# A second expert table read in three ways: 128 tokens by products in float32r, 64 by fetched rows, 64 in plain float32 column tiles

## The chip, the core and the metric

The kernel runs on one core of a Trainium2 chip. The metric is the device time of one execution in microseconds, here the median of three. A core has a matmul engine (PE), a vector engine (DVE), an activation engine (ACT), a general engine (POOL), a sequencer that issues transfers (SP), and 16 DMA engines between the chip's memory and the on-chip buffers. Matmuls write to PSUM, which has eight banks of 128 partitions by 512 float32.

## What is computed

Two transformer blocks on 256 tokens of width 1024. The change lies in the expert layer (PEER) of the first block. Each token has 8 heads; each head picks 16 of 16384 experts, so a token has 128 slots, and a slot is an index (i, j) of 128 by 128 keys with a weight g. Cut to what matters:

```python
idx, g = ...                     # top 16 per head; g is a softmax over them
ue = u_tab[ib]                   # first table: one row of 1024 per slot
act = jax.nn.gelu(jnp.einsum("phkd,pd->phk", ue, tb))
ve = v_tab[ib]                   # second table
out = jnp.einsum("phk,phkd->pd", gb * act, ve)
```

## The kernel before

The kernel doesn't gather expert rows. It computes the activation of every expert for every token and gives the experts that a token didn't choose the weight zero. The tables are cut into 128 pieces of 128 experts (512 KB each, partition i, piece j). The **first table** (stages `early` and `inner`) gives for each piece a block of activations, 128 experts by 256 tokens, kept in `arena`. The **second table** (stage `outer`) multiplies each piece, weighed by the coefficients g * act, into the output: tokens are in two tiles of 128 (tile 0 and tile 1), the output has two halves of 512 columns, so there are four PSUM banks, 0 and 1 for tile 0, 2 and 3 for tile 1.

Precision: each float32 matrix is split into a high and a low float32r part (ACT casts, `take_high` L870; DVE subtracts, `take_low` L1754), and a product is made of three float32r products: low times high, high times low, high times high. `project_tile` (L1329) does this for one tile and one piece: two halves by three, six matmuls of 512 columns; `project_out` (L1348) does both tiles, twelve.

Weights reach the coefficients in two ways. 128 tokens of tile 0 and 16 of tile 1 (`EXTRA`) are **routed**: POOL scatters their weights with indirect DMAs into a table in memory, `routed` (L797, L805), and for each piece SP loads a slice of 128 by 144 (L694), by which DVE multiplies the activations (`weigh`, L2153). For the other 112 tokens, weights are put in place on chip: for **groups** of four tokens DVE and ACT build one-hot matrices (L2168, L2171, L1022, L1031), PE multiplies them (L1452 to L1454, four plain float32 products of 128 columns), and ACT and DVE bring the result to the activations (L1065, L2207). There are 28 groups, one behind each of 28 of the 32 pairs of pieces in `inner`.

Order in `outer`: pieces go through a ring of four slots. SP loads piece j + 4 into `raw` once DVE has split piece j; ACT and DVE split it once PE has finished the slot's former piece. For each piece ACT casts the coefficients of two pieces ahead (`coef_high_part`, L1011), DVE subtracts (`coef_low_part`, L2158), DVE weighs three ahead. The last four pieces (`HOLD`) go tile by tile, so that tile 0 is complete four half-steps before tile 1; then come the residual sum (`add_experts`, L2220, L2225), a norm (L854, L1801, L770 on POOL, L2233), transposes of the result on PE (`turn`, L1265, L1271) with ACT and DVE behind them (L889, L1774), and the value projection of the next block, `values_of_diff` (L1471).

Another stage counts as a reference for prices: in the second attention, `mix_values` (L1618, L1634) makes plain float32 products of 64 output partitions, alternately in partitions 0 to 63 and 64 to 127.

Of the kernel before, what the change touches and what calls it, by code (L numbers as in the profile page):

```python
# [70 lines left out]
EXTRA = 16  # L71
SPREAD = PARTS // EXTRA
OF_HEAD = 16 // SPREAD
ROUTED = PARTS + EXTRA
GROUPS = (SEQ - ROUTED) // 4
SLOTS = HEADS * 16
ZERO_PARTS = 18
# [125 lines left out]
def piece_v(j, it=0):  # L203

    return Piece("outer", j, it, 4)
# [28 lines left out]
def build(nc, x, w_mix, w_gate, w_out, w_query, keys, u_tab, v_tab, diff_qk, diff_v, diff_out,  # L234
# [3 lines left out]
    with ctx:  # L238
# [6 lines left out]
        routed = nc.dram_tensor("routed", (NKEYS, PARTS, ROUTED), F32, kind="Internal").ap()  # L245
        repacked = nc.dram_tensor("repacked", (PARTS, 2 * EXTRA), F32, kind="Internal").ap()
# [4 lines left out]
        h_tok = sb("h_tok", [PARTS, TB * D])  # L251
        x_parts = sb("x_parts", [PARTS, 2 * KC * SEQ], F32R)
        both = x_parts[:, :].rearrange("p (k h t) -> p k h t", h=2, k=KC)
        xh, xl = both[:, :, 0], both[:, :, 1]
        yh = sb("yh", [PARTS, 2 * SEQ], F32R)
        yl = sb("yl", [PARTS, 2 * SEQ], F32R)
# [17 lines left out]
        with ExitStack() as over_arena:  # L274
# [5 lines left out]
            over("below_held_y", 4096, F32)  # L280
# [36 lines left out]

        def w_high(p, lo=0, n=D):
# [33 lines left out]
        def activations_of(j, it=0):  # L352

            return at(arena, it * (4 * SEQ) + j * SEQ, SEQ)

        def groups_until(p):

            return min(GROUPS, max(0, (p - LEAD + 1) * GROUPS // (PAIRS - LEAD - 1)))

# [47 lines left out]
        routed_part = [h_tok[:, 512 * n:512 * n + ROUTED] for n in range(4)]  # L407
        by_spread = [h_tok[:, (8 + a) * PARTS:(9 + a) * PARTS].rearrange("p (q n) -> p q n", q=SPREAD) for a in range(2)]
        extra_weight, extra_index = (t.rearrange("p q n -> p n q") for t in (by_spread[0], by_spread[1].bitcast(U32)))
        packed_weight = params[:, 64:64 + EXTRA]  # L410
        packed_index = params[:, 64 + EXTRA:64 + 2 * EXTRA].bitcast(U32)
# [76 lines left out]
        token, token_extra = stats[:, 44:45], stats[:, 45:46]  # L488
# [18 lines left out]
        scattered_extra, packed_out, packed_in = sem("scattered_extra"), sem("packed_out"), sem("packed_in")  # L507
# [3 lines left out]
        routed_loaded = [sem(f"routed_loaded{n}") for n in range(4)]  # L511
# [33 lines left out]
        ffn_sems = [{n: sem(f"ffn{l}_{n}") for n in ("gate_half", "up_half", "conv_ready", "silu_ready", "hid_ready", "hid_high", "hid_low")} for l in range(2)]  # L545
# [53 lines left out]
        def outer_steps(eng, step):  # L599

            for j in range(5):
                step(j, 0)
            with eng.Fori(0, 28) as it:
                for j in range(5, 9):
                    step(j, it)
            for j in range(NKEYS - 11, NKEYS):
# [17 lines left out]
        def _(sp):  # L624
            def load(p, src, n=D):
# [3 lines left out]
                sp.dma_start(cols(raw, p, 0, n), src).then_inc(slot_loaded[p.slot], 16)  # L629
# [30 lines left out]
            by_place = repacked.rearrange("(q t) (a n) -> a t q n", t=EXTRA, a=2)  # L660
            for k in range(EARLY, NKEYS):
                if k == EARLY + 10:
                    sp.wait_ge(chosen_ready, ROUNDS)
                    for a in range(2):
                        sp.dma_start(by_place[a], by_spread[a][0:EXTRA]).then_inc(packed_out, 16)
                if k == EARLY + 12:
                    sp.wait_ge(packed_out, 32)
                    sp.dma_start(params[:, 64:64 + 2 * EXTRA], repacked).then_inc(packed_in, 16)
                load(piece_u(k), u_tab[k])

            def outer_step(j, it):
                if j == NKEYS - 10:
                    sp.dma_start(ffn_params, ffn_params_in).then_inc(ffn_params_loaded, 16)
# [1920 lines left out]
```

## Time and profile before

| | us |
|---|---|
| median of 3 executions | 1634.46 (1633.75 to 1635.37) |
| span of the profiled execution | 1633.6 |
| first table, second half (`inner`) | about 450 to 653 |
| second table (`outer`) | about 653 to 1004 |

The profile comes from one execution. Its span runs from the first to the last instruction; what lies around it makes up the rest of the execution's time. A matmul's record is longer than its share of PE's time, since matmuls are pipelined: the distance between two starts is what one costs. A plain float32 product stands in the trace as two records.

### The profile page before, as it was taken

What the parts mean: (1) busy time and instruction counts of PE and PEld (TensorE: products, weight loads), DVE (VectorE), ACT (ScalarE), POOL (GpSimd) and SP (SyncE); (2) the same over time, 40 slices, a digit from 0 to 9 for tenths busy, and PEclk for the clock granted to TensorE, in tenths of its full rate; (3) what the DMA queues carried; (4) which work ended last, traced back from release to release, by engine and by line L of the source; (5) the groups of instructions that cost most, each with busy time, mean ns of one, the idle gap of its engine ahead of it and who ended that gap; (6) DMA issues with size and microseconds to landing.
All of it is one profiled execution on the core that took longest, in us unless ns stands there. A gap on an engine that the chain in (4) does not pass through costs nothing.

```text
span 1633.6 us, 29015 instructions
## 1 busy us (share of the span) xinstructions
PE 1614.6 (99%) x10027; PEld 1435.7 (88%) x10027; DVE 1274.2 (78%) x2416; ACT 927.0 (57%) x1571; POOL 322.8 (20%) x193
## 2 busy tenths in 40 slices
PE   9999999999999999999999999999999999999998
PEld 8999899999988888888888887988888888788886
DVE  7888878987988887766666667778777877587777
ACT  5776655455566665555555555665555555555554
POOL 1000002878878882000000000010000000000000
PEclk9999999999999999999999999999999999999999
DMA  6766766766777775777777786445666754356663
GB/s 237 237 232 231 257 193 188 177 174 175 181 182 157 166 158 167 222 218 221 220 221 219 221 258 200 157 144 170 195 189 185 203 164 145 115 194 186 188 186 109
DMA packets 126803, 312.09 MB, mean 191 GB/s; under 512 B 35200, under 2 KB 53376, under 8 KB 126336
## 3 DMA queue, kind: packets, MB, share of 16 engines
q1 hardware_dynamic: 101664, 296.02, 59.2%
q0 software_dynamic: 23328, 9.52, 4.7%
q10 hardware_dynamic: 1728, 5.45, 1.0%
q8 instruction: 52, 0.85, 0.2%
q14 instruction: 31, 0.25, 0.0%
HBM read 298.78 MB, written 11.62 MB: 190 GB/s over the span
## 4 chain that ended last, share of the span: by engine, by line
PE 86%; issue 7%; DVE 4%; ACT 1%; DMA 1%; POOL 0%; POOLq 0%; DVEq 0%; SPq 0%; ACTq 0%
PE ps L1299 16%; PE ps L1341 10%; PE ps L1343 10%; PE ps L1345 10%; PE ps L1281 9%; PE ps L1282 9%; PE ps L1283 9%; PE ps L1301 8%; PE ps L1453 2%; PE ps L1312 1%; DVE low L1757 1%; DVE held_low L1757 0%; PE ps L1428 0%; DVE h_tok L1818 0%; DMA raw<-in_diff_v 0%
## 5 line engine op out<-in xcount | busy, mean ns | idle before, releaser
L1757 DVE TENSOR_TENSOR low<-raw,high 128x1024 fp32r<-128x1024 f32 (+1 forms) x516 | 622.3, 1211 | 125.9 <-ACT high L877 123.0
L877 ACT ACTIVATE high<-raw 128x1024 fp32r<-128x1024 f32 (+1 forms) x517 | 539.3, 1046 | 268.7 <-PE ps L1283 141.4
L1299 PE MATMUL ps<-x_parts,high 128*128 128x512 f32 x1184 | 423.0, 400 | 0.0
L1281 PE MATMUL ps<-x_parts,low 128*128 128x256 f32 x1328 | 377.9, 285 | 0.9 <-DVE x_parts L1876 0.9
L1282 PE MATMUL ps<-x_parts,high 128*128 128x256 f32 x1328 | 375.7, 283 | 0.0
L1283 PE MATMUL ps<-x_parts,high 128*128 128x256 f32 x1328 | 375.7, 283 | 0.0
L1301 PE MATMUL ps<-x_parts,low 128*128 128x256 f32 x1184 | 332.2, 281 | 0.0
L797 POOL DMA_INDIRECT routed<-h_tok,subln x128 | 258.9, 2023 | 122.9 <-DVE h_tok L2150 72.4
L1299 PEld LDWEIGHTS ps<-x_parts,high 128*128 128x128 f32 x1184 | 222.5, 188 | 52.9
L1281 PEld LDWEIGHTS ps<-x_parts,low 128*128 128x128 f32 x1328 | 254.8, 192 | 2.7 <-issue 1.1
L1282 PEld LDWEIGHTS ps<-x_parts,high 128*128 128x128 f32 x1328 | 254.8, 192 | 0.0
L1283 PEld LDWEIGHTS ps<-x_parts,high 128*128 128x128 f32 x1328 | 254.8, 192 | 0.0
L1301 PEld LDWEIGHTS ps<-x_parts,low 128*128 128x128 f32 x1184 | 223.7, 189 | 1.5
L1341 PE MATMUL ps<-high,yl 128*128 128x512 f32 x640 | 197.7, 390 | 0.0
L1343 PE MATMUL ps<-low,yh 128*128 128x512 f32 x640 | 197.3, 389 | 0.0
L1345 PE MATMUL ps<-high,yh 128*128 128x512 f32 x640 | 197.1, 389 | 0.0
L770 POOL TENSOR_TENSOR stats<-stats 128x1 f32<-128x1 f32 x14 | 7.9, 568 | 914.5 <-DVE stats L1801 914.5
L1016 ACT ACTIVATE yh<-arena 128x256 fp32r (+1 forms) x124 | 51.9, 420 | 164.1 <-PE ps L1345 163.1
L1343 PEld LDWEIGHTS ps<-low,yh 128*128 128x128 f32 x640 | 120.2, 188 | 25.4
L1345 PEld LDWEIGHTS ps<-high,yh 128*128 128x128 f32 x640 | 120.2, 188 | 25.1
L1341 PEld LDWEIGHTS ps<-high,yl 128*128 128x128 f32 x640 | 117.5, 188 | 24.2 <-issue 0.3
L1767 DVE TENSOR_TENSOR yl<-arena,yh 128x256 fp32r<-128x256 f32 x168 | 71.2, 424 | 75.8 <-ACT yh L1016 69.6
(363 smaller groups left out, 1781.7 us busy)
## 6 DMA issues: line engine op xcount, KB each, us to landing
raw<-in_u_tab SPq DMA_DIRECT2D x128, 512.0 KB
raw<-in_v_tab SPq DMA_DIRECT2D x128, 512.0 KB
raw<-in_ffn_in SPq DMA_DIRECT2D x88, 512.0 KB
raw<-in_w_mix SPq DMA_DIRECT2D x56, 512.0 KB
raw<-in_ffn_out SPq DMA_DIRECT2D x44, 512.0 KB
routed<-arena POOLq DMA_DIRECT2D x18, 512.0 KB, 4.5
h_tok<-routed SPq DMA_DIRECT2D x128, 72.0 KB, 3.3
raw<-in_w_query SPq DMA_DIRECT2D x16, 512.0 KB
```

The lines of the kernel that those rows point to most:

```text
L797: pool.indirect_dma_start(entries, bass.IndirectOffsetOnAxis(ap=slot_index[:, n:n + 1], axis=0), slot_weight[:, 0, n:n + 1], None, compute ...
L877: a.activation(w_high(p, 0, n), cols(raw, p, 0, n), ACT.Copy).then_inc(slot_high[p.slot], 1)
L1281: pe.matmul(dst, left[1], right[0], start=start, stop=False)
L1282: pe.matmul(dst, left[0], right[1], start=False, stop=False)
L1283: return pe.matmul(dst, left[0], right[0], start=False, stop=stop)
L1299: pe.matmul(bank(b).rearrange("p (h t) -> p h t", h=2), cols(high, p, k * PARTS, PARTS), both[:, k], start=(k == 0), stop=False)
L1301: ins = pe.matmul(bank(b, 0, SEQ), cols(low, p, k * PARTS, PARTS), chunk_of(xh, k), start=False, stop=(k == KC - 1))
L1341: pe.matmul(bank(2 * t + half), x_low, w_high(p, half * HALF, HALF), start=first, stop=False)
L1343: pe.matmul(bank(2 * t + half), x_high, w_low(p, half * HALF, HALF), start=False, stop=False)
L1345: ins = pe.matmul(bank(2 * t + half), x_high, w_high(p, half * HALF, HALF), start=False, stop=stop)
L1757: v.tensor_tensor(w_low(p, 0, n), cols(raw, p, 0, n), w_high(p, 0, n).bitcast(F32), ALU.subtract).then_inc(slot_low[p.slot], 1)
L1767: return v.tensor_tensor(dst, src, src_high.bitcast(F32), ALU.subtract)
```

## The change

128 tokens of tile 0 stay as they are. Tile 1 is cut in two halves of 64 tokens, and nothing of it goes through float32r splits any more.

- The **rest** (tokens 64 to 127 of tile 1): still all experts, weighed by groups, now 16 groups instead of 28. Each piece is multiplied in plain float32 from the unsplit `raw`: one product for each half of the columns, with 64 output partitions, in bank 2's upper and bank 3's lower partitions (`rest_product`). It stands one piece ahead of tile 0's products, and SP may overwrite a raw slot only behind it (`raw_read`).
- The **gathered** tokens (0 to 63 of tile 1): ACT copies their activations to `stage` eight pieces at a time and writes them to a table in memory, `acts`. POOL fetches for each token the 128 activations and the 128 rows of the second table that it chose, with indirect DMAs, and multiplies activations by weights. Two tokens a time, PE adds four products of 32 output partitions (`rows_product`), one pair behind every fourth piece from the ninth on; the window with one filled column puts each token in its row. The last two pairs come at the end.
- Bank 3 thus holds its two halves of tokens the other way round: ACT copies it, and PE brings it into order in bank 7.
- The extra scatters, their transfers and waits go; the routed table is turned round and loaded for four pieces at once; SP's and PE's loops over the second table are unrolled; the body of ACT's and DVE's loops has eight steps instead of four; one set of semaphores serves both feed-forward stages.

The diff's core:

```diff
-ROUTED = PARTS + EXTRA
-GROUPS = (SEQ - ROUTED) // 4
+GATHERED = 64
+ROUTED = PARTS
+GROUPS = (SEQ - ROUTED - GATHERED) // 4
+PAIRED = GATHERED // 2
+LATE_PAIRS = 2
...
# SP
+                if 4 <= j < NKEYS - HOLD:
+                    sp.wait_ge(raw_read, j - 3)
+                load(piece_v(j), v_tab[j])
...
+                if j >= 7 and j % 4 == 3:
+                    m = (j + 1) // 4
+                    if m < NKEYS // 4:
+                        sp.wait_ge(coef_ready, j - 3)
+                        load_routed(m)
...
# POOL
+            def gather_rows(n):
+                for t in range(2):
+                    r = PAIRED * t + PAIRED - 1 - n
+                    pool.indirect_dma_start(row_home(n, t), None, rows_of_v,
+                                            bass.IndirectOffsetOnAxis(ap=row_index[:, r:r + 1], axis=0)).then_inc(row_loaded[n % 2], 16)
...
+            for n in range(PAIRED - 2):
+                pool.wait_ge(c_ready, n + 1)
+                gather_acts(n + 2)
+                pool.wait_ge(pair_mixed, n + 1)
+                gather_rows(n + 2)
+                coefficients(n + 2)
...
# ACT
+            def stage_acts(m):
+                j_end = DUMP * (m + 1)
+                a.wait_ge(gelu_ready, j_end if j_end <= EARLY else EARLY + (j_end - EARLY) // 2)
+                if m >= 1:
+                    a.wait_ge(dumped, 16 * m)
+                a.activation(stage[:, :].rearrange("p (j t) -> p j t", j=DUMP), gathered_acts(m), ACT.Copy).then_inc(staged, 1)
...
+                if k == 2:
+                    a.wait_ge(halves_done, 1)
+                    a.activation(swapped, bank(3), ACT.Copy).then_inc(half_copied, 1)
...
# PE
+            def rest_product(j):
+                p = piece_v(j)
+                pe.wait_ge(coef_ready, j + 1)
+                pe.wait_ge(slot_loaded[p.slot], p.loads)
+                pe.matmul(bank(2)[GATHERED:PARTS, :], dense_rest(j), raw_of(p, 0, HALF), start=(j == 0), stop=(j == NKEYS - 1))
+                ins = pe.matmul(bank(3)[0:GATHERED, :], dense_rest(j), raw_of(p, HALF, HALF), start=(j == 0), stop=(j == NKEYS - 1))
...
+            def rows_product(n):
+                pe.wait_ge(c_ready, n + 1)
+                pe.wait_ge(row_loaded[n % 2], 32 * (n // 2 + 1))
+                for t in range(2):
+                    for half in range(2):
+                        lo = PAIRED * t + GATHERED * half
+                        ins = pe.matmul(bank(2 + half)[lo:lo + PAIRED, :], window(n, t), row_home(n, t)[:, half * HALF:(half + 1) * HALF],
+                                        start=(n == 0), stop=(n == PAIRED - 1))
...
+            after = {8 + 4 * n: n for n in range(PAIRED - LATE_PAIRS - 1)}
+            after[NKEYS - HOLD - 1] = PAIRED - LATE_PAIRS - 1
+            def outer_step(j):
+                if j + 1 < NKEYS - HOLD:
+                    rest_product(j + 1)
+                pe.wait_ge(coef_low, j + 1)
+                last = j == NKEYS - 1
+                ins = project_tile(piece_v(j), 0, *y_parts(j, NKEYS), 0, first=(j == 0), last=last)
...
             for j in range(NKEYS - HOLD, NKEYS):
                 if j == NKEYS - 1:
                     turn(h_tok, 2, (0, 1))
-                project_tile(piece_v(j), 1, *y_parts(j, NKEYS), 0, first=False, last=(j == NKEYS - 1))
+                rest_product(j)
+            for n in range(PAIRED - LATE_PAIRS, PAIRED):
+                rows_product(n)
...
+                    if k == 0:
+                        pe.wait_ge(half_copied, 1)
+                        pe.matmul(bank(7)[0:GATHERED, :], ident[:, GATHERED:PARTS], swapped, start=True, stop=True)
+                        pe.matmul(bank(7)[GATHERED:PARTS, :], ident[:, 0:GATHERED], swapped, start=True, stop=True).then_inc(tile_done[1], 1)
...
# DVE
+                    v.wait_ge(dumped, 16 * (NKEYS // DUMP - 1))
                     coef_low_part(0)
                     coef_low_part(1)
```

## Rows read from the trace of the kernel before

**Rows 1.** The page: span, busy time, granted clock in 40 slices.
```profile
span 1633.6 us, 29015 instructions
PE 1614.6 (99%) x10027; PEld 1435.7 (88%) x10027; DVE 1274.2 (78%) x2416; ACT 927.0 (57%) x1571; POOL 322.8 (20%) x193
...
PEclk9999999999999999999999999999999999999999
```

**Rows 2.** Stretches: us, then busy time (instructions) of each engine; clock, DMA, GB/s.
```profile
450.00:640.00 190.00, 190.00 (x1161) 168.31 (x1160) 157.24 (x262) 126.69 (x258) 146.32 (x80) 1.00 0.71 164
656.00:984.00 328.00, 328.00 (x1449) 271.69 (x1448) 225.66 (x365) 165.61 (x242) 0.00 (x0) 1.00 0.77 225
```

**Rows 3.** Groups by line (656 to 984 us: busy, mean ns), then the chain there.
```profile
L1345 PE MATMUL ps<-high,yh 128*128 128x512 f32 x484 | 148.9, 389 | 0.0
...
656.07 0.45 PE ps L1345 x2
...
699.59 0.45 PE ps L1345 x2
```

**Rows 4.** L1453 by itself, then its first group of records in the chain.
```profile
L1453 PE MATMUL ps<-h_tok x196: 270/275/275, 464.8 to 641.7; 128*128 128x128 f32 x196
L1453 PE MATMUL ps<-spare,h_tok x28: 275/275/275, 471.9 to 641.9; 128*128 128x128 f32 x28
...
464.94 0.89 PE ps L1453 x8
```

**Rows 5.** Timeline of PE around L1634 at two places: start, us, instruction.
```profile
1361.31 0.87 PE L1634 MATMUL ps<-arena 128*64 128x256 f32 x8
1362.11 0.38 PE L1281 MATMUL ps<-x_parts,low 128*128 128x256 f32 x1
...
1370.26 0.28 PE L1282 MATMUL ps<-x_parts,high 128*128 128x256 f32 x1
1370.38 0.28 PE L1283 MATMUL ps<-x_parts,high 128*128 128x256 f32 x1
1370.59 0.44 PE L1634 MATMUL ps<-arena 128*64 128x256 f32 x2
1371.39 0.39 PE L1281 MATMUL ps<-x_parts,low 128*128 128x256 f32 x1
1371.61 0.28 PE L1282 MATMUL ps<-x_parts,high 128*128 128x256 f32 x1
```

**Rows 6.** Timeline of POOL: the last indirect DMAs.
```profile
606.25 1.55 POOL L797 DMA_INDIRECT routed<-h_tok,subln  x1 [0.30 <-issue]
608.11 1.54 POOL L797 DMA_INDIRECT routed<-h_tok,subln  x1 [0.30 <-issue]
609.95 2.51 POOL L797 DMA_INDIRECT routed<-h_tok,subln  x1 [0.31 <-issue]
...
625.86 1.54 POOL L805 DMA_INDIRECT routed<-params  x1 [0.30 <-issue]
```

**Rows 7.** Stretches as in rows 2, where the DMA engines carry most.
```profile
190.00:195.00 5.00, 5.00 (x24) 4.09 (x23) 3.99 (x6) 4.22 (x5) 1.58 (x3) 1.00 0.96 362
990.00:1000.00 10.00, 10.00 (x45) 8.26 (x44) 7.34 (x13) 6.38 (x9) 0.00 (x0) 1.00 0.80 286
```

**Rows 8.** Timeline behind the second table; in brackets the wait before it.
```profile
1001.63 1.32 PE L1271 MATMUL ps<-consts,h_tok 128*128 128x128 f32 x8 [0.98 <-DVE h_tok L2233]
1002.33 1.26 ACT L889 ACTIVATE x_parts<-ps 128x512 fp32r<-128x512 f32 x2 [2.38 <-PE ps L1271]
1003.69 1.38 DVE L2225 TENSOR_TENSOR h_tok<-arena,ps 128x512 f32<-128x512 f32 x2
1007.11 1.41 DVE L2233 SCALAR_TENSOR_TENSOR h_tok<-h_tok,stats,arena 128x512 f32<-128x512 f32 x2
1008.31 0.60 PE L1271 MATMUL ps<-consts,h_tok 128*128 128x128 f32 x4
```

**Rows 9.** The DMA issues: KB each, median us from issue to landing.
```profile
arena<-h_saved SPq DMA_DIRECT2D x1, 1024.0 KB, 7.3
```

More of the change, by code:

```diff
@@ L255, in build @@
         yh = sb("yh", [PARTS, 2 * SEQ], F32R)
+        with ExitStack() as over_y:
+            stage = over_y.enter_context(nc.sbuf_tensor("stage", [PARTS, DUMP * GATHERED], F32))
         yl = sb("yl", [PARTS, 2 * SEQ], F32R)
@@ L316, in cols, with raw_of @@
             return t[:, p.slot * D + lo:p.slot * D + lo + n]
+        def raw_of(p, lo=0, n=D):
+            if p.held is not None and p.held[0] == "late":
+                return late_raw[:, p.held[1] * D + lo:p.held[1] * D + lo + n]
+            return cols(raw, p, lo, n)
         def w_high(p, lo=0, n=D):
@@ L352, in activations_of, with dense_rest, weighed_until @@
         def activations_of(j, it=0):
-            return at(arena, it * (4 * SEQ) + j * SEQ, SEQ)
+            return at(arena, it * (BODY * SEQ) + j * SEQ, PARTS)
+        def dense_rest(j):
+            return part(j * SEQ + PARTS + GATHERED, SEQ - PARTS - GATHERED)
         def groups_until(p):
             return min(GROUPS, max(0, (p - LEAD + 1) * GROUPS // (PAIRS - LEAD - 1)))
+        def weighed_until(p):
+            return sum(1 for i in range(p) if groups_until(i))
         def first_of(g):
@@ L876, in take_high @@
                     a.wait_ge(slot_done[p.slot], p.free)
-                a.activation(w_high(p, 0, n), cols(raw, p, 0, n), ACT.Copy).then_inc(slot_high[p.slot], 1)
+                a.activation(w_high(p, 0, n), raw_of(p, 0, n), ACT.Copy).then_inc(slot_high[p.slot], 1)
             def ahead(p, n=D):
@@ L984, in gelu_early @@
                 a.wait_ge(slot_done[p.slot], p.done)
-                a.activation(activations_of(k), bank(4 + k % 4, 0, SEQ), ACT.Gelu_apprx_tanh).then_inc(gelu_ready, 1)
+                a.activation(part(k * SEQ, SEQ), bank(4 + k % 4, 0, SEQ), ACT.Gelu_apprx_tanh).then_inc(gelu_ready, 1)
             for it in range(ROUNDS):
@@ L1466, in _ @@
+            pe.wait_ge(pair_weighed, weighed_until(PAIRS - 1))
+            rest_product(0)
+            for j in range(NKEYS):
+                outer_step(j)
             for j in range(NKEYS - HOLD, NKEYS):
@@ L1989, in _ @@
             link(v.tensor_reduce(token, lam_prod, AX.X, ALU.add))
-            v.tensor_scalar(token_extra, token, float(PARTS), None, ALU.add)
+            link(v.tensor_reduce(sign, perm, AX.X, ALU.add))
             mix_round(KC - 1, last=True)
@@ L2133, in _ @@
                 chain.wait()
-                chain.step(v.tensor_scalar(first_place[:, 0:32], slot_i[:, 0, heads], float(ROUTED), token, ALU.mult, ALU.add))
-                chain.step(v.tensor_scalar(first_place[:, 32:64], slot_i[:, 1, heads], float(ROUTED), token_extra, ALU.mult, ALU.add))
+                chain.step(v.tensor_scalar(first_place[:, 0:32], slot_j[:, 0, heads], float(ROUTED), token, ALU.mult, ALU.add))
                 v.wait_ge(exp_ready, it + 1)
@@ L2178, in _ @@
                     one_hots(0)
[L2179 removed]
                     one_hots(1)
+                    v.tensor_scalar(first_place, of_j[:, 0:GATHERED], float(GATHERED), None, ALU.mult)
+                    chain.step(v.scalar_tensor_tensor(out=row_index, in0=of_j[:, 0:GATHERED], scalar=float(PARTS), in1=of_i[:, 0:GATHERED],
+                                                      op0=ALU.mult, op1=ALU.add))
+                    chain.wait()
+                    link(v.tensor_tensor(first_place, first_place, iota[:, 0:GATHERED], ALU.add))
+                    v.scalar_tensor_tensor(out=act_index, in0=of_i[:, 0:GATHERED], scalar=float(NKEYS * GATHERED), in1=first_place,
+                                           op0=ALU.mult, op1=ALU.add).then_inc(index_ready, 1)
                 if p == PAIRS - 1:
```

239 lines of the change are left out of this document (138 added, 101 removed).

## The prediction

> **What bounds the kernel now.** I read four views in this order. The page comes first: TensorE (PE) is busy for 1614.6 of 1633.6 us, at full granted clock in every slice [rows 1], so the sum has to be made on PE. The stretches come second: from 656 to 984 us, the loop over the second table, PE is busy for 328.00 of 328.00 us, while VectorE (DVE) works 225.66, ScalarE (ACT) 165.61, GpSimd (POOL) nothing, and the DMA engines carry 225 GB/s [rows 2]. In the second half of the loop before it (450 to 640 us) PE is again busy for 190.00 of 190.00 [rows 2]. So in both stages a nanosecond of PE work is a nanosecond of the result, and all that other engines gain or lose is covered up to their idle time. The groups by line and the chain come third: 484 matmuls on L1345, nearly as many on L1341 and L1343, and one product of 512 columns advances the chain by 0.2267 us (from 656.07 to 699.59 us stand 192 of them: 43.52/192) [rows 3]. A piece costs 12 of them, 2.72 us. The timeline of a later stage comes last, as the only place where products of 64 output partitions run in this kernel [rows 5].
>
> **What is removed.** The second token tile loses its six float32r products a piece: 128 x 6 x 0.2267 = 174.1 us. In the loop before, 28 one-hot groups become 16. A group is four plain float32 products of 128 columns, which the trace shows as eight records and the chain as 0.89 us [rows 4]; there are 28 such places (196 + 28 records). Twelve fewer are 12 x 0.89 = 10.7 us. Sixteen scatters on POOL go too; POOL ends its last at 627.4 us [rows 6], more than 25 us ahead of the stretch that starts at 656, so that is worth nothing.
>
> **What is added on PE: the rest product.** For each piece, 64 tokens go as two plain float32 products of 512 columns: one in output partitions 64 to 127 (bank 2), one in 0 to 63 (bank 3). Plain float32 costs 0.89/4 = 0.2225 us per 128 columns [rows 4], thus 0.89 us for 512: nearly four times float32r. Two in a row would be 1.78 us against the 1.36 removed. Whether the two run side by side is seen at L1634: four products of 64 output partitions, alternating between the two halves, 256, 256, 128 and 128 columns. Two records start together at 1370.59, and all is over 0.80 us later, when L1281 starts [rows 5]. One after another they would need 768 x 0.2225/128 = 1.33 us, in pairs 0.67. So they run in pairs. The same rows give what the excursion costs besides: from L1283 at 1370.38 to L1282 at 1371.61 are 1.23 us; without L1634 it would be two regular distances of 0.12 (1370.26 to 1370.38), so 0.99 us were added for 0.67 of work. The 0.32 us are a gap ahead of L1634, one behind it, and a slow first product after it (0.22 instead of 0.12). A rest product therefore costs 0.89 + 0.32 = 1.21 us where 1.36 are removed: 0.15 us won a piece, not the 0.47 that the columns promise.
>
> The Trainium skill ("TensorE: Matmul & The Clock Gate", Part 3, on packing small matmuls) says that matmuls start and end in strict program order. A product's two records stand one behind the other in the program, so by that rule only a product's second record and the next one's first could overlap, and a pair would take 1.5 times 0.89 us. The 0.80 us of L1634 speak against it [rows 5].
>
> **Row products.** Each of 32 token pairs adds four products of 32 output partitions and 512 columns, in four strips, on gathered rows. No row shows four strips. The lower bound is four at once, 0.89 us; two at once, as L1634 shows, are 1.78; one by one 3.56. I take 0.89, since the two strips at L1634 did not slow each other at all, and keep 1.78 for the range. A pair in the loop lies between first-tile products and a rest product, so it adds one further regrouping of the array, about 0.1 us (L1634 starts 0.21 us after L1283, regular is 0.12) [rows 5]: 30 x 1.0 = 30 us; the last two come at the end.
>
> The same page (Part 3, measured speedup) gives 2.38 for three strips. By that ratio four would run at 3.2 instead of 4, and 32 pairs would cost 7 us more; an estimate by that page that no row here bears out.
>
> **The sum on PE.** 123 excursions x 1.21 = 148.8; the opening rest product shares the excursion of the second: 0.9; 30 pairs: 30.0; at the end four rest products and two pairs, 6 x 0.89 = 5.3, with some 0.75 of regrouping around the transposes between them; the matmuls that swap the halves of bank 3, 1.2. That is 187.0 against 174.1 removed: +12.9. With the groups (-10.7): +2.2 us.
>
> **The seam behind the loop.** PE now has 18 products (4.08 us) between the first tile's last one and the transposes at L1271, and still waits 0.98 us for L2233 there [rows 8]. After the change it has three rest products and one excursion, 2.99 us: +1.1 us of wait. The second tile's sum gets a longer way: ACT copies bank 3 (0.63 us, half of the two copies L889), PE swaps it behind one first-tile step (1.36 + 1.21), DVE adds (0.69, half of L2225). The add ends some 2.4 us later than now, PE arrives 1.2 us later at the transposes at 1008.31, and about 0.5 us of slack stand there today (the first half of L2233 ends at 1007.8) [rows 8]: +0.8 us. Together +1.9.
>
> **Work beside it.** ACT gets 15 copies of 512 columns (0.63 us each) and 16 DMA issues in the first loop; it is busy 126.69 of 190 us there [rows 2], so they are covered. In the second loop ACT and DVE get less to do than today's 165.61 and 225.66 of 328 us, since the coefficients that they split are half as wide [rows 2]. DVE's new wait for the dumps stands ahead of the first split coefficients; behind it the last pair's sums are queued, and PE now asks for those coefficients two rest products (2 us) later than before: covered. SP's new wait for the rest product delays a piece's load; behind it on the queue stand the next pieces and the routed chunks. A raw slot is then free for about 9 us (four pieces less one excursion), and a transfer of twice the size lands in 7.3 us [rows 9], so it is covered too. ACT's wait for one dump before the next copy holds back its later casts, but a dump has eight pieces, some 22 us, to land.
> POOL must issue four indirect DMAs a pair. An issue takes 1.54 us, sometimes 2.5, plus 0.30 [rows 6]: 7.4 to 11.4 us, and 0.6 for the product, in a period of 4 x 2.57 + 1.0 = 11.3 us. I take the lower end, as two of three issues have it. The first pair is due after the ninth piece, some 24 us into the loop; POOL needs eight issues before, 15 to 23 us, and the last dump's landing: near the edge at the upper end, for a few us once. The DMA engines must carry 4 x 512 KB of pieces, 256 KB routed and 1 MB of rows in 11.3 us, 302 GB/s, where they carry 225 now [rows 2]. They reach 362 over 5 us and 286 over 10 us [rows 7], so I take it as covered, though not by much.
>
> **Forecast.** The profiled execution spans 1633.6 us, 0.9 below the median of 1634.46; I add the difference to the median: 2.2 + 1.9 = 4.1, **1638.6 us**. Its own range is 1632 to 1646: the result hangs on 0.32 us x 125 excursions, and 0.03 us more or less on each are 4 us.
>
> **Rivals.**
> *Regrouping costs little in this loop* (faster). The 0.32 us come from a stage with short products; if the long products of 512 columns hide the gap and the first weights, 125 x 0.32 + 30 x 0.1 = 43 us go: 1596; if half, 1617. It decides the sign as soon as an excursion costs less than 0.29 us. For it: the price is known from L1634 alone, which follows short products of 256 columns. Against: at 1361.31 and at 1370.59 the way to L1281 is the same 0.80 us, so the price doesn't waver [rows 5].
> *Four strips go two by two*: 32 x 0.89 = +28.5, 1667 us. For: two streams are all that a row shows. Against: nothing was slowed between the two.
> *Supply*: were 286 GB/s all that lasts, four pieces would take 11.9 instead of 11.3 us: 29 x 0.6 = +18, 1657. POOL at 2.5 us an issue comes to the same 12 us. For: no row shows 302 GB/s for longer than 5 us. Against: the 5 us at 362 [rows 7].
> *The side-by-side does not hold*: strips one by one add 32 x 2.67 = 85 us (1724); if a pair takes 1.5 times 0.89 and four strips 2.5 times, 128 x 0.45 + 32 x 1.33 = 100 us (1739). Against: L1634 [rows 5].
>
> **Chances.** Forecast 0.45, cheap regrouping 0.22, two by two 0.16, supply 0.13, no side-by-side 0.04. The range, 1620 to 1668, takes in the forecast, two by two, most of supply and a small part of cheap regrouping: about 0.8. About 0.2% (3.3 us) is what a measurement of this kernel can tell from no change. Faster than that: 0.20 of the cheap regrouping and 0.02 of the forecast, 0.22. Within it (up to 1637.7): 0.16 of the forecast and 0.02 of the rival, 0.18. Slower: 0.60.
>
> **What would show it.** On the changed kernel's timeline: from the last first-tile product of a piece to the second of the next, 1.21 us more than regular, in a piece of 2.57 us; two records of the rest starting together; four of a row product starting together and 0.9 us until the next line. PE idle: none in the loop, near 2 us at L1271 behind it. 128 group records (16 x 8) in the first loop. A wait of PE for a raw load or for POOL's coefficients in the loop would show the supply rival; a piece below 2.4 us the cheap regrouping; row products of 1.8 us the two-by-two. A forecast that misses by more than 8 us is wrong in one of these three prices.

## The result, and the profile after

The changed kernel takes 1650.91 us (median of four executions, 1645.97 to 1653.86) against 1634.91 for the kernel before: a ratio of 1.0092, interval 1.0073 to 1.0111 (it isn't formed from these two medians, whose quotient is 1.0098). It is slower, by 16.0 us where 4.1 were forecast; the range (1620 to 1668) holds it, the forecast's own range (1632 to 1646) doesn't.

The page of the changed kernel, its span and its engines, answers to [rows 1]:

```profile
span 1652.1 us, 28109 instructions
...
PE 1624.3 (98%) x9935; PEld 1303.9 (79%) x9935; DVE 1228.5 (74%) x2357; ACT 906.4 (55%) x1526; POOL 467.3 (28%) x336
```

PE is busy for 9.7 us more than before, and the span is 18.5 us longer: nearly half of the loss is PE that waits. The stretches (columns as in rows 2) say where:

```profile
450.00:640.00 190.00, 190.00 (x1135) 167.69 (x1135) 145.62 (x224) 116.52 (x214) 122.67 (x65) 1.00 0.70 185
656.00:984.00 328.00, 327.12 (x1375) 147.62 (x1374) 194.13 (x348) 150.95 (x230) 158.91 (x148) 1.00 0.85 302
1000.00:1020.00 20.00, 14.30 (x59) 5.90 (x59) 7.97 (x12) 6.01 (x8) 0.77 (x2) 0.83 0.47 182
1010.00:1017.00 7.00, 6.74 (x29) 2.49 (x29) 1.56 (x3) 1.19 (x2) 0.00 (x0) 0.55 0.00 1
```

In the two loops PE has no gaps worth naming; in the second the DMA engines carry 302 GB/s instead of 225 [rows 2]. At the seam behind the second table it stands still for 5.7 of 20 us, and then works seven microseconds at a mean granted clock of 0.55, near the lower of its two levels (1.2 GHz, half of 2.4). The waits of PE that are new or longer (what waited, for whom; us, times, longest):

```profile
PE ps L1387 <- DVE h_tok L2390: 5.4, 2, 4.7
...
PE ps L1782 <- ACT arena L1263: 1.7, 1, 1.7
PE ps L1578 <- DVE arena L2304: 1.6, 2, 0.8
...
PE ps L1452 <- DVE held_y L1922: 1.0, 1, 1.0
```

A piece of the loop, and one with a row pair (timeline of PE: start, us, instruction; L1578 and L1579 are the rest product, L1590 the row products, L1457 to L1461 the first tile's):

```profile
844.22 0.64 PE L1578 MATMUL ps<-raw,arena 128*64 128x512 f32 x1
844.22 0.64 PE L1579 MATMUL ps<-raw,arena 128*64 128x512 f32 x1
...
845.23 0.74 PE L1457 MATMUL ps<-high,yl 128*128 128x512 f32 x2
...
846.83 0.64 PE L1578 MATMUL ps<-raw,arena 128*64 128x512 f32 x1
...
849.43 1.06 PE L1590 MATMUL ps<-v_rows,h_tok 128*32 128x512 f32 x8
850.43 0.64 PE L1578 MATMUL ps<-raw,arena 128*64 128x512 f32 x1
```

The two halves of a rest product start together; a piece takes 2.61 us (844.22 to 846.83; 2.57 forecast), and a row pair adds 1.00 (849.43 to 850.43), as forecast. So a piece costs some 0.03 us more than forecast. The larger surprise is at the seam. First ACT there (in brackets the wait before), DVE's sum, which the squares read, and PE:

```profile
1004.06 1.06 ACT L959 ACTIVATE high<-raw 128x1024 fp32r<-128x1024 f32 x1 [1.79 <-DMA raw<-in_diff_v]
1006.49 1.06 ACT L959 ACTIVATE high<-raw 128x1024 fp32r<-128x1024 f32 x1 [1.37 <-DMA raw<-in_diff_v]
1007.45 1.04 ACT L933 ACTIVATE arena<-h_tok 128x1024 f32<-128x1024 f32 x1
```

```profile
1003.45 1.28 DVE L2382 TENSOR_TENSOR h_tok<-arena,ps 128x512 f32<-128x512 f32 x2
```

```profile
1004.92 0.59 PE L1578 MATMUL ps<-late_raw,arena 128*64 128x512 f32 x1
...
1010.26 1.97 PE L1387 MATMUL ps<-consts,h_tok 128*128 128x128 f32 x8 [4.74 <-DVE h_tok L2390]
1012.16 1.12 PE L1578 MATMUL ps<-late_raw,arena 128*64 128x512 f32 x1
...
1014.06 2.98 PE L1590 MATMUL ps<-arena,h_tok 128*32 128x512 f32 x16
1016.97 0.74 PE L1457 MATMUL ps<-high,x_parts 128*128 128x512 f32 x2
```

Before, the same chain cost PE 0.98 us [rows 8]: the last cast of the next block's value pieces stood ahead of the squares (L854) there too, but was done when the sum was (998.76):

```profile
997.82 1.06 ACT L877 ACTIVATE high<-raw 128x1024 fp32r<-128x1024 f32 x1 [0.22 <-DMA raw<-in_diff_v]
998.80 1.06 ACT L854 ACTIVATE arena<-h_tok 128x1024 f32<-128x1024 f32 x1
```

Now the last two casts wait for a transfer each, and the squares (L933) stand behind them on ACT: the sum is done at 1004.73, the squares start 2.72 us later, and PE waits 4.74 us. Behind the wait the transposes take 1.90 us, a rest product 1.90, two row pairs 2.91: 6.71 us in all.

The ledger of the two profiled executions, in the prediction's parts (us; of its 5.3 + 0.75 us for the end, three rest products and 0.3 lie ahead of the transposes; the ends of the parts are starts of PE's instructions, 653.52 and 641.71 for the second table's first product, 1004.18 and 1016.97 for the first value product, 1039.64 and 1054.18 for the next stage's L1571, now L1726):

| part | forecast | measured |
|---|---|---|
| ahead of the first table's second half | 0 | +0.24 |
| twelve groups fewer | -10.7 | -12.05 |
| second table, up to the wait at the transposes | +9.97 | +16.68 |
| wait at the transposes | +1.1 | +3.76 |
| from the transposes to the first value product | +1.76 | +4.16 |
| value products | +2.0 | +1.75 |
| everything behind | 0 | +3.96 |
| sum | +4.13 | +18.50 |

### The profile page after: what moved, and what is told of

Its sections match the earlier page's. It is cut to its first block, busy times and chain, and to the rows that moved or that the text cites. A ratio compares the mean times of both kernels' runs of the same rounds, so it can differ in the third digit from the quotient of the medians.

```text
span 1652.1 us, 28109 instructions
## 1 busy us (share of the span) xinstructions
PE 1624.3 (98%) x9935; PEld 1303.9 (79%) x9935; DVE 1228.5 (74%) x2357; ACT 906.4 (55%) x1526; POOL 467.3 (28%) x336
## 4 chain that ended last, share of the span: by engine, by line
PE 84%; issue 8%; DVE 4%; DMA 2%; ACT 1%; POOL 0%; POOLq 0%; DVEq 0%; ACTq 0%; SPq 0%
PE ps L1415 16%; PE ps L1397 9%; PE ps L1398 9%; PE ps L1399 9%; PE ps L1417 8%; PE ps L1457 8%; PE ps L1578 7%; PE ps L1459 6%; PE ps L1461 6%; PE ps L1590 2%; PE ps L1569 1%; PE ps L1428 1%; DMA raw<-in_v_tab 1%; DVE low L1912 1%; DMA raw<-in_diff_v 1%
## 5 line engine op out<-in xcount | busy, mean ns | idle before, releaser
L852 POOL DMA_INDIRECT routed<-h_tok,subln x128 | 262.4, 2050 | 135.7 <-DVE h_tok L2297 67.9
L1457 PEld LDWEIGHTS ps<-high,yl 128*128 128x128 f32 x392 | 61.4, 188 | 104.5 <-DVE yl L1922 67.3
L1457 PE MATMUL ps<-high,yl 128*128 128x512 f32 x392 | 135.8, 428 | 0.0
L1578 PE MATMUL ps<-raw,arena 128*64 128x512 f32 x248 | 132.7, 617 | 1.7 <-DVE arena L2304 1.6
L1579 PE MATMUL ps<-raw,arena 128*64 128x512 f32 x248 | 132.7, 617 | 0.0
L1459 PE MATMUL ps<-low,yh 128*128 128x512 f32 x392 | 122.4, 393 | 0.0
L1461 PE MATMUL ps<-high,yh 128*128 128x512 f32 x392 | 121.9, 392 | 0.0
L867 POOL DMA_INDIRECT v_rows<-in_v_tab,consts x60 | 75.6, 1259 | 157.9 <-PE ps L1590 137.0
L1124 ACT ACTIVATE yh<-arena 128x128 fp32r (+1 forms) x124 | 38.0, 307 | 105.4 <-PE ps L1461 104.9
```

The costliest lines, as they stand in the source:

```text
L852: pool.indirect_dma_start(entries, bass.IndirectOffsetOnAxis(ap=slot_index[:, n:n + 1], axis=0), slot_weight[:, 0, n:n + 1], None, compute ...
L1457: pe.matmul(bank(2 * t + half), x_low, w_high(p, half * HALF, HALF), start=first, stop=False)
L1459: pe.matmul(bank(2 * t + half), x_high, w_low(p, half * HALF, HALF), start=False, stop=False)
L1461: ins = pe.matmul(bank(2 * t + half), x_high, w_high(p, half * HALF, HALF), start=False, stop=stop)
L1578: pe.matmul(bank(2)[GATHERED:PARTS, :], dense_rest(j), raw_of(p, 0, HALF), start=(j == 0), stop=(j == NKEYS - 1))
```

## The experiments

**Casts behind the squares.** ACT and DVE take the last two value pieces later; nothing else moves (its lines are one higher).

```diff
 # ACT, outer_step
-                ahead(piece_v(j, it))
+                if j < NKEYS - 2:
+                    ahead(piece_v(j, it))
...
-            norm(2, 2, [], False)
+            norm(2, 2, [Piece("diff_v", 2), Piece("diff_v", 3)], False)
 # DVE
             add_experts(0)
-            ahead(piece_v(NKEYS - 2))
             variance(2, 0, EPS_RMS)
             scale_by_rows(0)
+            ahead(piece_v(NKEYS - 2))
```

> Only the order on ACT and DVE at the seam is changed: the casts of the third and fourth value piece of the next block stand behind the first tile's squares (ACT) and behind its scaling (DVE) instead of ahead of them. Theory (queue): in the changed kernel the squares start at 1007.45 us, though the sum that they read is done at 1004.7, because a cast that waits for a transfer until 1006.49 stands ahead of them. Then PE's wait at the transposes falls from 4.74 to about 2.2 us; with the shorter wait the 1.2 GHz stretch behind it (some 2.4 us lost) may go as well: 2.5 to 5 us less than the changed kernel's 1650.9, so 1646 to 1648.5. Rival (supply): the value pieces themselves are what is late, and the wait comes back at the products that read them: no gain, 1651.

Measured: 1646.96 (1644.42 to 1647.96), ratio 1.0068 (1.0054 to 1.0082), 3.95 us less than the changed kernel (2.8 less than its repeat below, 1649.72). Its timelines of ACT and PE:

```profile
1005.39 1.06 ACT L933 ACTIVATE arena<-h_tok 128x1024 f32<-128x1024 f32 x1 [2.49 <-DVE h_tok L2383]
```

```profile
1008.22 1.32 PE L1388 MATMUL ps<-consts,h_tok 128*128 128x128 f32 x8 [2.09 <-DVE h_tok L2391]
1009.47 0.64 PE L1579 MATMUL ps<-late_raw,arena 128*64 128x512 f32 x1
...
1010.48 1.93 PE L1591 MATMUL ps<-arena,h_tok 128*32 128x512 f32 x16
1012.33 0.73 PE L1458 MATMUL ps<-high,x_parts 128*128 128x512 f32 x2
```

The squares now wait for what they read (DVE's sum), PE's wait is 2.09 instead of 4.74 us, and the clock held: transposes, rest product and row pairs take 1.25, 1.01 and 1.85 us, 4.11 instead of 6.71. The queue theory holds; the value pieces were not missed at their products.

**Fillers in the wait.**

```diff
 # PE
                 if j == NKEYS - 1:
+                    keep_warm(6, 16)
                     turn(h_tok, 2, (0, 1))
```

> Sixteen small products on the identity are put on PE between the third held rest product and the transposes, inside the wait of 4.74 us; they feed nothing. Theory (clock): the wait for the scaled rows ends when it ended before, since DVE and ACT set it, but PE's granted clock stays at 1.00 through 1010 to 1017 us, so that transposes, last rest product and last two row pairs take about 4.3 instead of 6.7 us: 2.4 us less, 1648.5. Rival: the stretch of 6.7 us is slow for another reason (regrouping of the array, waits for rows), and nothing changes: 1651.

Measured: 1646.23 (1645.04 to 1647.40), ratio 1.0067 (1.0053 to 1.0081).

```profile
1003.85 3.84 PE L1393 MATMUL ps<-consts 128*128 128x128 f32 x32
1009.05 1.32 PE L1387 MATMUL ps<-consts,h_tok 128*128 128x128 f32 x8 [1.37 <-DVE h_tok L2391]
...
1013.16 0.73 PE L1457 MATMUL ps<-high,x_parts 128*128 128x512 f32 x2
```

The section behind takes 4.11 us here too (1009.05 to 1013.16): 2.6 of its 6.71 us were the clock. The gain, 4.7 us (3.5 against the repeat), is larger than the 2.4 expected; the trace has neither the wait of 0.96 us for the last coefficients nor the 1.7 us at L1782, which other executions have, so the surplus isn't the fillers' for certain.

**Without the late rows.** The fetches of the last two row pairs are left out, so their products use other data; PE's wait for them goes too.

```diff
 # POOL
                 pool.wait_ge(pair_mixed, n + 1)
-                gather_rows(n + 2)
+                if n + 2 < PAIRED - LATE_PAIRS:
+                    gather_rows(n + 2)
...
```

> Leaves out the fetches of the last two row pairs (2 MB, on the DMA queues from 988 to 1007 us in the changed kernel); their products read what stands there. Theory (the value pieces of the next block land late because they share the DMA engines with these fetches): the last of them lands at about 1003 instead of 1006.5, the squares start 2 to 3 us earlier, PE's wait of 4.74 us falls to about 2: 1646 to 1648.5. Rival (they are late because they are issued late, behind the wait for the rest products that read their slots): landing within 1 us of 1006, 1650 to 1651.

Measured: 1647.12 (1645.38 to 1648.94), ratio 1.0071 (1.0056 to 1.0087). Its ACT, then PE:

```profile
1003.49 1.06 ACT L960 ACTIVATE high<-raw 128x1024 fp32r<-128x1024 f32 x1 [1.54 <-DMA raw<-in_diff_v]
1004.77 1.06 ACT L960 ACTIVATE high<-raw 128x1024 fp32r<-128x1024 f32 x1 [0.23 <-DMA raw<-in_diff_v]
1005.74 1.04 ACT L934 ACTIVATE arena<-h_tok 128x1024 f32<-128x1024 f32 x1
```

```profile
1008.54 1.32 PE L1388 MATMUL ps<-consts,h_tok 128*128 128x128 f32 x8 [1.80 <-DVE h_tok L2391]
```

The last cast starts at 1004.77 instead of 1006.49, although this trace's loop ran a microsecond later, and PE's wait is 1.80 us. The four value pieces one by one, from the timelines of SP and ACT (issue, start of the cast, us between; an asterisk where the cast didn't wait for the transfer):

| piece | before | changed | without the late rows |
|---|---|---|---|
| 1 | 985.68, 990.97: 5.3* | 991.28, 998.56: 7.3 | 993.50, 999.10: 5.6* |
| 2 | 988.39, 995.25: 6.9 | 993.54, 1001.21: 7.7 | 996.03, 1000.90: 4.9* |
| 3 | 990.09, 996.53: 6.4 | 995.08, 1004.06: 9.0 | 997.57, 1003.49: 5.9 |
| 4 | 991.78, 997.82: 6.0 | 996.62, 1006.49: 9.9 | 1000.32, 1004.77: 4.5 |

So the fetches delay the value pieces on their way. They are not issued late: this run issues them 2.2 to 3.7 us later than the changed kernel does and still casts the last two earlier. Even so the squares start at 1005.74 and the sum ends at 1005.01; 0.7 us behind the last cast remain.

**Two rest products in one excursion.**

```diff
 # PE
-                if j + 1 < NKEYS - HOLD:
-                    rest_product(j + 1)
+                if j % 2 == 0:
+                    for k in (j + 1, j + 2):
+                        if k < NKEYS - HOLD:
+                            rest_product(k)
...
-            after = {8 + 4 * n: n for n in range(PAIRED - LATE_PAIRS - 1)}
+            after = {9 + 4 * n: n for n in range(PAIRED - LATE_PAIRS - 1)}
```

> The rest products of two pieces stand together ahead of every second piece's first-tile products, and the row pairs stand directly ahead of them; 62 instead of 123 excursions, the same products. Theory (a fixed price of an excursion, 0.32 to 0.35 us beside the 0.89 us of the product): 61 x 0.32 to 0.35 = 20 to 21 us less, and 30 row pairs join an excursion that is there anyway as before: 1630 to 1631 instead of 1650.9. Rival (the excess belongs to the products, not to the change of shape): no change, 1651. Rival (the raw ring can't give two pieces one step earlier, or the coefficients can't): PE waits for loads or coefficients, some 0.5 us or more each two pieces, and most of the 20 us is gone: 1640 to 1651.

Measured: 1663.26 (1662.16 to 1664.50), ratio 1.0174 (1.0159 to 1.0190): slower by 12, outside all three expectations. The waits of PE, then a stretch of its timeline, then DVE's:

```profile
PE ps L1578 <- DVE arena L2306: 28.3, 38, 1.6
```

```profile
843.81 0.59 PE L1578 MATMUL ps<-raw,arena 128*64 128x512 f32 x1
...
845.20 0.64 PE L1578 MATMUL ps<-raw,arena 128*64 128x512 f32 x1 [0.79 <-DVE arena L2306]
```

```profile
843.52 1.22 DVE L1914 TENSOR_TENSOR low<-raw,high 128x1024 fp32r<-128x1024 f32 x1 [0.45 <-ACT high L959]
844.66 0.28 DVE L1924 TENSOR_TENSOR yl<-arena,yh 128x128 fp32r<-128x128 f32 x1
844.87 0.28 DVE L2306 TENSOR_TENSOR arena<-arena,h_tok 128x128 f32 x1
```

Two steps without a stall take 4.81 us, where two of the changed kernel take 5.20: the price of an excursion is there. But the second rest product, now a step earlier, waits for DVE's `weigh` of its piece, and that stands on DVE behind the split of a later piece (L1914), which waits for ACT's cast. `weigh` touches the first 128 columns of a piece's activations; the rest is columns 192 to 255.

**The same without that wait.**

```diff
-                pe.wait_ge(coef_ready, j + 1)
+                pe.wait_ge(coef_ready, min(j + 1, 3))
```

> As the run with two rests, and the rest products from the fourth piece on no longer wait for DVE's multiplication by routed weights. Theory (the 28.3 us that PE waited there came from that wait, behind the routed chunk's landing, once in four pieces): the stalls go, and 62 x 0.39 = 24 us and the opening 1.6 us show in full: 1650.9 - 25.6 = 1625. Rival (supply, 321 GB/s wanted): some 8 us of it lost, 1633. Rival (it was the raw pieces that were late, put down to DVE by the profile): the stalls stay, 1655 to 1663.

Measured: 1629.78 (1628.59 to 1630.74), ratio 0.9965 (0.9951 to 0.9978). A stretch of the loop and its timeline:

```profile
800.00:900.00 100.00, 100.00 (x450) 51.82 (x452) 61.88 (x112) 48.30 (x75) 53.16 (x50) 1.00 0.88 320
```

```profile
807.66 1.07 PE L1590 MATMUL ps<-v_rows,h_tok 128*32 128x512 f32 x8
808.65 0.64 PE L1578 MATMUL ps<-raw,arena 128*64 128x512 f32 x1
...
809.56 0.59 PE L1578 MATMUL ps<-raw,arena 128*64 128x512 f32 x1
...
809.99 0.59 PE L1578 MATMUL ps<-raw,arena 128*64 128x512 f32 x1
...
810.52 0.73 PE L1457 MATMUL ps<-high,yl 128*128 128x512 f32 x2
```

PE has no gap at 320 GB/s, so neither supply nor the raw pieces bind in this stretch; it was the wait on DVE (my expectation named a routed chunk behind it; the rows above show DVE's own queue). 21.1 us are gained, not 25.6: the seam's waits are longer in this trace (5.0 and 1.8 us).

**28 row pairs less.** PE leaves out the products of the second to the twenty-ninth pair; fetches, waits and coefficients stay, and the next rest product releases the rows' buffer.

```diff
 # PE
...
                 pe.wait_ge(row_loaded[n % 2], 32 * (n // 2 + 1))
+                if 0 < n < PAIRED - LATE_PAIRS - 1:
+                    return
```

> Leaves out the products of 28 of the 32 row pairs on PE (the second to the twenty-ninth); the fetches, the waits for them and the coefficients stay, and the release of their buffers is signalled by the next rest product. Theory (a pair costs 1.0 us of PE and its transfers are covered): 28 x 1.0 = 28 us less, 1623. Rival (supply): four pieces, 256 KB of routed weights and 1 MB of rows in 10.4 us are 330 GB/s; if the DMA engines or POOL's issues hold only the 302 of the changed kernel, the period stays near 11.4 us and little is gained: 1640 to 1651, with waits of PE for raw pieces or rows.

Measured: 1632.49 (1629.20 to 1637.39), ratio 0.9986 (0.9977 to 0.9995): 18.4 us less. A step without a pair takes 2.60 us, with one 3.60, so 28 us left PE; 8.3 came back as PE's waits at L1578 for `weigh` (ten times, up to 3.0 us). The price of a pair stands; that the transfers take the rest, as the rival has it, doesn't follow, since the kernel above moves as much without a gap.

**All row products in one strip.** For 29 pairs the four products go to partitions 0 to 31 of bank 2, so the fetched tokens' sums are others.

```diff
-                        ins = pe.matmul(bank(2 + half)[lo:lo + PAIRED, :], window(n, t), ...
+                        one = 0 < n < PAIRED - LATE_PAIRS
+                        if one:
+                            lo = 0
+                        ins = pe.matmul(bank(2 if one else 2 + half)[lo:lo + PAIRED, :], window(n, t), ...
```

> The four products of 29 of the 32 row pairs all go to the same 32 partitions of bank 2 instead of four strips (so the fetched tokens' sums are not what they should be); number and size of the products stay. Theory (strips run side by side only because they lie in different partitions of the array): four one after another, 3.56 instead of 0.89 us, 29 x 2.67 = 77 us more: 1728. Rival (the four records that start together are an artefact of the trace, and the place of the outputs does not matter): 1651.

Measured: 1718.83 (two executions), ratio 1.0510 (1.0491 to 1.0529). PE's timeline:

```profile
804.64 3.62 PE L1593 MATMUL ps<-v_rows,h_tok 128*32 128x512 f32 x8
808.19 0.64 PE L1578 MATMUL ps<-raw,arena 128*64 128x512 f32 x1
```

A pair takes 3.55 us instead of 1.00. Times 29 that is 74 us more, and 67.9 are measured: the loop is slower, asks for 249 GB/s instead of 302, and at the seam PE's wait falls to 0.9 us. So the strips do run four at once, and a loop with a lower rate has the shorter wait at the seam.

**The changed kernel once more.**

> The changed kernel once more, unchanged, for its spread (1646 to 1654 so far) and for a second trace of the two places where one trace alone was read. Theory (the seam's late transfers are in every execution): median 1648 to 1652; a wait of 4 to 5 us at the transposes and a granted clock below 1.00 behind it again. The 1.7 us wait of PE for the turned probabilities in the first attention, behind one late query piece, stood in the traces of the changed kernel and of the run with casts behind the norm, not in those with fillers or with two rests; if it belongs to the change it stands here too, if it is chance it may not, and the span is then some 2.5 us shorter.

Measured: 1649.72 (1648.80 to 1651.85), ratio 1.0086 (1.0072 to 1.0100). The trace repeats the seam, 4.72 us of wait and then transposes of 1.71 us; the section behind the wait takes 5.60 us, at a mean granted clock of 0.76 from 1010 to 1017 us (6.71 us at 0.55 in the first trace), so the clock costs 1.5 us here and not 2.6. It also repeats the wait at L1782, 1.55 us. Seven of the twelve traces of changed kernels have that wait, 1.45 to 1.79 us, each time behind an ACT cast that waited about 3 us for a query piece; in two of the seven the granted clock of the seven microseconds from a microsecond ahead of its end was 0.76, in five it was 1.00. It stands in the kernel without the late fetches, and among the four kernels with two rests in one, so no edit here rules it; what does stays open.

**All edits together.** Two rests in one excursion, without the wait; all four casts at the seam behind the first tile's last coefficients, the last two behind the squares; on PE the last rest product and one late row pair ahead of the transposes.

```diff
...
 # PE
             for j in range(NKEYS - HOLD, NKEYS):
-                if j == NKEYS - 1:
-                    turn(h_tok, 2, (0, 1))
                 rest_product(j)
-            for n in range(PAIRED - LATE_PAIRS, PAIRED):
-                rows_product(n)
+            rows_product(PAIRED - 2)
+            turn(h_tok, 2, (0, 1))
+            rows_product(PAIRED - 1)
```

> Four edits together: the rest products of two pieces in one excursion; after the first three pieces the rest products no longer wait for DVE's multiplication by routed weights, which touches other columns; at the seam all four casts of the next block's value pieces, on ACT and DVE, stand behind the first tile's last coefficients and behind its squares or scaling; on PE the last rest product and one late row pair stand ahead of the transposes. Theory: 62 excursions fewer at 0.39 us (4.81 us for two steps in the run with two rests, against 2 x 2.60) are 24 us, the opening stalls 1.6, at the seam the waits of 4.74 and 0.96 us and 2.4 us at 1.2 GHz: 1650.9 - 24 - 1.6 - 8 = 1617 us. Rival (supply): four pieces take 10.6 us then, 321 GB/s; the run without 28 row pairs moved 320 and lost 8 us to waits, so 1625. If the price of an excursion were not what held the changed kernel up: 1640 to 1650.

Measured: 1623.93 (1621.79 to 1625.12), ratio 0.9929 (0.9916 to 0.9943): 27 us below the changed kernel and 11.3 below the one before (1635.21 beside this run), 7 short of the theory. In the loop it isn't the rival's supply: from 700 to 900 us PE has no gap. At the seam PE still waits 2.17 us; DVE's sum of the first tile waits there for the norm's gain:

```profile
982.79 1.28 DVE L2387 TENSOR_TENSOR h_tok<-arena,ps 128x512 f32<-128x512 f32 x2 [2.21 <-DMA arena<-in_rows]
```

**The gain loaded earlier**, with all edits:

```diff
-                if j == NKEYS - 4:
+                if j == NKEYS - 8:
                     load_rows(0, 1)
```

> As the run with all four edits, with ACT's load of the norm's gain (512 KB) issued four steps earlier. In that run DVE's sum of the first tile at 982.79 us waited 2.21 us for this load, issued at 974.56. Theory (it is the next late one at the seam): sum, squares and scaling come 2 us earlier, PE's wait of 2.17 us at the transposes goes: 1621.5 to 1622. Rival (another transfer of the same crowd takes its place): 1624.

Measured: 1624.05 (1623.27 to 1625.41), ratio 0.9929 (0.9915 to 0.9942): no gain. The sum comes 1.2 us earlier and PE doesn't wait at the first tile's transposes, but the last pieces of the second table are late instead, and PE waits for coefficients that stand on DVE behind the split of one of them (row of PE's timeline):

```profile
978.97 0.73 PE L1460 MATMUL ps<-late_high,held_y 128*128 128x512 f32 x2 [1.48 <-DVE held_y L1926]
```

**Three rests in one excursion**, with all edits, and the row pairs moved ahead of the excursions:

```diff
...
-                if j % 2 == 0:
-                    for k in (j + 1, j + 2):
+                if j % 3 == 0:
+                    for k in (j + 1, j + 2, j + 3):
```

> As the run with all four edits, with the rest products of three pieces in one excursion (41 excursions instead of 62) and the row pairs put ahead of the excursions, every third or sixth step. Theory (price of an excursion 0.39 us): 21 x 0.39 = 8 us less than 1623.9: 1616. Rival (supply): four pieces in 10.5 us are 325 GB/s, and a piece is wanted one step earlier than with two, so PE waits for raw pieces or rows: 1622 to 1632.

Measured: 1633.53 (1627.59 to 1638.44), ratio 0.9987 (0.9974 to 1.0001). PE's waits in and behind the loop:

```profile
PE ps L1581 <- DMA raw<-in_v_tab: 8.6, 11, 1.6
PE ps L1593 <- POOL h_tok L880: 3.1, 1, 3.1
...
PE ps L1593 <- DMA arena<-in_v_tab,consts: 1.9, 1, 1.9
```

Three steps without a stall take 7.03 us (2.34 a step against 2.41 with two), so the price of an excursion shows again; but now the raw pieces are late, at 316 to 331 GB/s, and the time lies above even the rival's 1632. With two rests PE had no gap at 318 to 322 GB/s (700 to 900 us), so the rate alone doesn't explain it: here each third piece is also wanted a step earlier from a ring of four slots. That this is the reason is not tested. It is a limit of supply, but not the steady rate that the prediction's rival names.

## Why the prediction was right, and where it was not

**The sign and its mechanism were right; the size was not, and that the range holds it is partly luck.** The range went up to 1668 for rivals that did not come true, and the time lies 5 us above the forecast's own 1646. A rest product in two column tiles costs nearly what it replaces, and the row pairs make it dearer. The three prices that it rested on: an excursion 1.24 us (2.60 less 1.36) for 1.21; a row pair 1.00 for 1.0; four strips at once (1.00 against 3.55 us in one strip, a ratio of 3.5). The Trainium skill, "TensorE: Matmul & The Clock Gate", Part 3, gives 2.38 for three strips; the 3.2 for four that the prediction estimated from it is too low here. The 0.32 us of regrouping, taken from L1634 alone [rows 5], are 0.39 by the run with two rests (5.20 less 4.81), and the product itself, behind another one, 0.86 instead of 0.89 (0.43 for each of its two pairs of records: 809.56 to 809.99 in the run without the wait): both errors are small and of opposite sign. Small as they are, they weigh: the second table took 6.7 us more than forecast up to the transposes, the largest single item of the ledger. 123 times 0.03 are 3.7 of them; PE's waits for coefficients, 1.6 us at the start and 0.96 at the end, are 2.6 more, put at nothing by the prediction; 0.4 stay open.

**The groups** were taken at 0.89 us, from the chain [rows 4]; 12.05/12 is 1.00. The timeline before gives 0.89 too, the slow product behind a group included (1.24 us from the product at 464.66 to that at 465.90, where 0.35 is regular), so the other 1.3 us of this part are not explained.

**The step that failed is the seam.** The prediction gave it +1.9 us: 1.1 of wait, worked out from PE's side alone (less work on PE ahead of the transposes), and 0.8 for the second tile. It let the other side of that wait, the chain through DVE's sum and ACT's squares, come when it came before, and it counted the last two row pairs as work of PE alone. The traces show 3.76 us of wait and 2.6 lost to the clock behind it (1.5 in the repeat), for which the forecast had no term. The fetches of those row pairs, 2 MB, run beside the loads of the next block's value pieces: in the five microseconds until PE stands at the transposes the DMA engines carry 413 GB/s (1000 to 1005 us), before the change 288 (995 to 1000). The pieces are cast up to 9.9 us after their issue instead of 6.9, and the squares of the norm are queued on ACT behind the casts of the last two. Take the 2.72 us that the squares come late from the wait of 4.74, and 2.02 are left, near the 0.98 + 1.1 of the prediction; the run that moves the casts measures 2.09, the one without the fetches 1.80. The 0.96 us of wait for the last coefficients have the same root: DVE makes them behind the split of the first value piece, whose cast waited 2.80 us for its transfer; without the fetches this wait is gone.

The wait that the prediction did name, SP's for the rest product, was indeed covered, at the seam too. Each value piece waits for the rest product of the piece that held its slot before; three of these four start by 988.18 us and the last at 990.78. The value pieces are issued from 991.28 to 996.62, each 0.07 us behind DVE's split of one of the last four pieces, and as long ahead of PE's arrival at the transposes as before (14.2 to 8.9 us against 15.0 to 8.9). The prediction's last sentence, that a miss of over 8 us would mean one of the three prices, was wrong: the miss is 12.3 us, the prices held to 0.03 us an excursion, and a chain that it had treated as settled did not.

**The rest of the miss**, 3.96 us behind the next stage's start, goes with the wait of 1.7 us at L1782 and the lower clock behind it. The profile is that of the slowest of the four executions, 3 us above their median; in the second trace, where the clock there is 1.00, this part is 1.45 us shorter. Over all twelve traces, the five without that wait run 593.9 to 594.7 us from the next stage's start to the end (594.0 before), the seven with it 595.6 to 597.9. The wait comes and goes from kernel to kernel, and no experiment here settles why.

**The rivals.** Cheap regrouping fell (0.39, not near zero), two by two fell, no side-by-side fell. Supply did not bind in the loop at 302 or 320 GB/s, against its reason that no row showed so much for long; it told at the seam, through the late value pieces, and in the loop with three rests. (Its four issues at 2.51 and 0.30 us are 11.2 us, not 11.4; nothing hangs on it.)

## What to carry to other kernels

When a change adds transfers near the end of a loop, price them against the next stage's loads that run beside them, and look at what is queued behind the casts of those loads: a wait that two chains set can't be worked out from one of them. An excursion with a fixed price is best made less often, as long as its pieces come in time: two rest products at once, without the wait for a write to other columns, turned a ratio of 1.0092 into 0.9965, and the edits at the seam brought it to 0.9929; three at once went back to 0.9987. A stall of PE can cost more than its length: behind 4.7 us of wait the next work took 2.6 us longer in one trace and 1.5 in another.

## What was not expected of the hardware

Four matmuls of 32 output partitions and 512 columns run at once at hardly a loss against one (1.00 us for all four, 3.55 one by one). Plain float32 rest products in a row cost 0.86 us each: their two halves, 64 output partitions and 512 columns each, run at once. After PE had waited 4.74 us, its granted clock was 0.55 in the mean of 1010 to 1017 us, and behind 4.72 us in the repeat 0.76; with a wait of 2.09 us, or with fillers in the longer one, it stayed at 1.00 there. The wait's length alone does not decide it: behind 1.66 us at L1782 the mean clock was 0.76, behind 1.79 us at the same place in the kernel with three rests it was 1.00.
